# Hybrid decoder layer on 8 cores: LayerNorm weight and bias applied at the eviction of the turned rows, a split unit first in attention, 31 products ahead of the first spreading of betas

## Chip, cores, metric

One Trainium2 chip, one program on its 8 cores, all data in float32. Each core computes 64 of the 512 rows of the output. The metric is the time of the slowest core in device microseconds, the median of several executions.

## What is computed

The reference, cut to what matters (widths: D = 2048, 512 rows, 256 memory rows, heads of 128):

```python
h = layer_norm(x, ln_emb_w, ln_emb_b)                 # (v - mean) * rsqrt(var + eps) * w + b
proj = h @ w_in                                       # q, k, v, z, a, b of 8 delta-net heads;
                                                      # q, k, v of 4 stick-breaking heads; q of 4 memory heads
# delta net: q, k, v through a causal convolution over 4 rows and silu, then
g = -exp(a_log) * softplus(gdn_a + dt_bias); beta = sigmoid(gdn_b)
o_gdn = gated_delta_rule_chunked(q, k, v, g, beta)    # * silu(z), normed
o_sb  = stick_breaking_attention(q_sb, k_sb, v_sb)    # A[t,s] = sigmoid(z_ts) * prod_{s<j<t} (1 - sigmoid(z_tj))
m = layer_norm(mem, ln_mem_w, ln_mem_b)
mk, mv = split(m @ w_mem_kv)
o_mem = softmax(qm @ mk.T * scale) @ mv
h1 = layer_norm(ALPHA * h + concat(o_gdn, o_sb, o_mem) @ w_out, ln1_w, ln1_b)
# PEER: top 16 of 128 x 128 product keys for each of 8 heads, gathers of rows of u and v
out = layer_norm(ALPHA * h1 + peer_ffn(h1, ...), ln2_w, ln2_b)
```

## The kernel before

Core n holds the rows 0 to 64 (n + 1) - 1 at the end of a tile of 512 rows; the rows ahead are zeros, and its own 64 rows are the last ones. Weights come as units of 128 x 2048 (1 MB) into slots of `w_raw`, in one fixed order on SyncE's queue; a unit's load waits until its slot was used (`load_unit`, `wait_slot`). Some units are split: ScalarE writes the high part in float32r (`split_hi`, L299), VectorE or GpSimd the low part (`split_lo` L306, `split_piece` L314, `split_rest` L320), and TensorE makes three products a block, 48 a unit (`project_split`, L337). The others are plain, 16 products a unit (`project_plain`, L346; the profile shows two passes for each). `w_hi` and `w_lo` hold two units, so a high part waits for the unit two before it to be used up. Phases are divided by barriers:

- `constants`: GpSimd makes the identity, triangles and masks, alone.
- `embed`: two memory tiles and four x tiles of 128 rows are normed, turned on TensorE (16 transposes of 128 x 128 a tile, L550) and evicted as a high part (ScalarE, L592) and a low part (VectorE, L629). The weight of the memory's LayerNorm is spread by TensorE (L564), centring and weight are one instruction on VectorE (L634), scale and bias another (L642). For x, ScalarE scales (L417), GpSimd multiplies by the weight (L432), VectorE adds the bias where the row is real (L650). TensorE's order: the memory tiles, project(0), project(1), x tile 0, project(2), x tile 1, and so on to project(7); each project is 48 products with 256 columns, copied by ScalarE (L596). The low part of a unit from 2 on is shared: GpSimd takes 1408 columns, VectorE 640. The core's own normed rows are stored to `h_kept` in memory and read again in the delta stage.
- `attention`: 4 heads, each with units SQ (plain), MQ (plain), SK (split), SV (split), with 512 columns for the split ones, and the attention's own small products in between, placed by hand. The scores of the first head need SQ and SK. Copies are ScalarE's (L850).
- `delta_net`: 8 heads, units Q, K, V, Z. First the gates (small links between VectorE, ScalarE and TensorE, the run sums written to memory and read back as `log_run`), K, V and Z of head 0; then `broadcast_betas(0)` (L1105) spreads a row of betas that VectorE makes (L1447, tile squares_k), then `fill(AHEAD)`, 31 products of the next head's K and Q, then `turn(0)`, which begins with the products kk (L1200). In each turn TensorE's stream of the next head's products is laid into the waits of VectorE's chain by the table `FILLS`. A first K product of head 1 waits for the copy of head 0's Z.
- `mix_out` and `experts`: output projection, LayerNorm, routing, then 64 steps of two gathers of 128 rows and two passes on VectorE.

ScalarE's order ahead of `turn(0)` is: take K, split_hi (1, K), tanh K, square(0), take V, split_hi (1, V) at L299, exp_of_runs(0) (L1330, waits for `log_run`), exp_of_decays(0), tanh V, take Z. VectorE's `decays(0)` waits for exp_of_runs, and `columns(0)`, which makes the row of betas, comes behind it.

## Time and profile before

| | us |
|---|---|
| median of 3 runs | 1200.75 (1185.31 to 1205.04) |
| the profiled execution | 1202.64 |
| its span, on the slowest core (core 4) | 1200.9 |
| the fastest core of it (core 6) | 1175.8 |
| busy on core 4: TensorE / VectorE / ScalarE / GpSimd | 760.2 / 802.9 / 211.9 / 363.0 |

Times in the rows are microseconds from the span's start unless marked ns. A timeline's row is: start, duration, engine, line, operation, output<-input, shape, count, and in brackets the idle time ahead and what ended it. PE is TensorE, PEld its weight loads, DVE VectorE, ACT ScalarE, POOL GpSimd, SPq SyncE's queue. PEclk is the granted clock, 1.00 for 2.4 GHz and 0.50 for 1.2 GHz.

### The profile page before, as it was taken

Reading aid. Unit: us, or ns where it says so; the run is one execution under the profiler, and the core shown is the slowest. Engines: PE = TensorE matmul, PEld = TensorE weight load, DVE = VectorE, ACT = ScalarE, POOL = GpSimd, SP = SyncE. Lnnn points to the kernel's source line nnn. Section 1 sums busy time; section 2 is a strip of 40 time slices with the busy share of each in tenths; the row PEclk is TensorE's granted clock in tenths of the full one; section 3 lists DMA queues with packets and bytes.
Section 4 is the critical chain, followed back from the end, with each engine's and each line's share of the span. In section 5 each row is a group of like instructions: output and inputs, shape, how many; then the busy total and the mean of one; then the engine's idle time right before and its main releaser. Section 6 shows DMA issues by size and latency. Waiting matters only on the chain. (4 is left out here: it accounts for less than half of the span.)

```text
span 1200.9 us, 11398 instructions; the slowest of 8 cores (1175.8 to 1200.9 us)
## 1 busy us (share of the span) xinstructions
PE 760.2 (63%) x4342; PEld 634.8 (53%) x4342; DVE 802.9 (67%) x1392; ACT 211.9 (18%) x377; POOL 363.0 (30%) x238
## 2 busy tenths in 40 slices
PE   3669999999989999999999988895000000000001
PEld 1669888886778888888888665684000000000000
DVE  5992101112356776767767796689798988989777
ACT  1543212122311122120221331111010010100000
POOL 3482333214010010100101100166645648466300
PEclk9878688899989999999999999998555555555556
DMA  7528431440532314313243699499999999999994
GB/s 241 184 104 271 170 94 48 140 140 2 104 113 102 114 45 141 97 57 110 49 137 115 201 315 344 164 326 315 340 346 341 330 343 341 330 341 341 338 342 149
DMA packets 38809, 243.84 MB, mean 203 GB/s; under 512 B 4801, under 2 KB 9185, under 8 KB 9441
## 3 DMA queue, kind: packets, MB, share of 16 engines
q0 software_dynamic: 18432, 134.23, 32.9%
q1 hardware_dynamic: 16626, 107.05, 27.9%
q10 hardware_dynamic: 3696, 1.84, 0.9%
q8 instruction: 34, 0.56, 0.2%
q14 instruction: 21, 0.17, 0.1%
HBM read 242.03 MB, written 1.06 MB: 202 GB/s over the span
## 5 line engine op out<-in xcount | busy, mean ns | idle before, releaser
L1908 PE MATMUL bank<-acc,both 128*64 128x512 f32 x8 | 5.6, 862 | 358.1 <-DVE acc L2024 358.1
L1908 PEld LDWEIGHTS bank<-acc,both 128*64 128x64 f32 x8 | 1.5, 200 | 361.5 <-issue 360.9
L337 PE MATMUL bank<-act_hi,w_hi 128*128 128x512 f32 x384 | 169.3, 441 | 2.1 <-PEq L176 2.1
L337 PE MATMUL bank<-act_hi,w_lo 128*128 128x512 f32 x384 | 165.1, 430 | 0.0
L337 PE MATMUL bank<-act_lo,w_hi 128*128 128x512 f32 x384 | 164.7, 429 | 0.0
L346 PEld LDWEIGHTS bank<-act_own,w_raw 128*128 128x128 f32 x768 | 126.9, 204 | 17.1 <-issue 1.7
L346 PE MATMUL bank<-act_own,w_raw 128*128 128x64 f32 (+1 forms) x768 | 119.4, 274 | 1.3 <-PEq L176 1.3
L1671 POOL TENSOR_TENSOR inv_norm<-sq_sum,half_neg 128x5 f32<-128x5 f32 x8 | 9.6, 1202 | 325.0 <-DVE sq_sum L1437 325.0
L306 POOL TENSOR_TENSOR w_lo<-w_raw,w_hi 128x2048 fp32r<-128x2048 f32 (+1 forms) x18 | 75.4, 4187 | 66.6 <-ACT w_hi L299 66.5
L337 PEld LDWEIGHTS bank<-act_hi,w_hi 128*128 128x128 f32 x384 | 76.5, 199 | 15.2 <-issue 6.3
L2024 DVE SCALAR_TENSOR_TENSOR acc<-w_raw,weights,acc 128x2048 f32<-128x2048 f32 x35 | 82.2, 2349 | 1.2 <-DMA w_raw<-in_peer_v,expert 0.3
L337 PEld LDWEIGHTS bank<-act_hi,w_lo 128*128 128x128 f32 x384 | 76.5, 199 | 11.3 <-issue 1.0
L337 PEld LDWEIGHTS bank<-act_lo,w_hi 128*128 128x128 f32 x384 | 76.6, 200 | 10.8 <-issue 1.9
L2067 POOL DMA_INDIRECT w_raw<-in_peer_v,expert x35 | 55.9, 1598 | 43.8 <-DVE acc L2024 35.0
L299 ACT ACTIVATE w_hi<-w_raw 128x2048 fp32r<-128x2048 f32 x33 | 62.8, 1905 | 24.6 <-DMA w_raw<-in_w_mem_kv 22.6
L1517 DVE TENSOR_TENSOR inv_t<-inv_t,bank 128x512 f32<-128x512 f32 x40 | 27.5, 688 | 46.2 <-PE bank L1228 46.0
L1925 ACT ACTIVATE dots<-dots 128x4 f32<-128x4 f32 x16 | 3.3, 205 | 294.5 <-DVE w_hi_raw L2008 82.1
L2008 DVE SCALAR_TENSOR_TENSOR act_lo_raw<-act_lo_raw,h 128x2048 f32<-128x2048 f32 x21 | 48.1, 2288 | 9.9 <-DMA act_lo_raw<-in_peer_u,expert 9.8
L894 DVE COPY att_o<-bank 64x256 f32<-64x256 f32 x4 | 1.7, 416 | 78.8 <-PE bank L771 78.8
L2024 DVE SCALAR_TENSOR_TENSOR acc<-act_hi_raw,weights,acc 128x2048 f32<-128x2048 f32 x21 | 49.3, 2348 | 1.2 <-DMA act_hi_raw<-in_peer_v,expert 0.5
L1228 PEld LDWEIGHTS bank<-inv_t,v_new 128*128 128x128 f32 x320 | 42.3, 194 | 7.9 <-DVE v_new L1506 5.6
L337 PE MATMUL bank<-mem_hi,w_hi 128*128 128x256 f32 x128 | 39.8, 311 | 10.3 <-DVE mem_lo L629 6.8
(347 smaller groups left out, 1824.8 us busy)
## 6 DMA issues: line engine op xcount, KB each, us to landing
w_raw<-in_w_gdn SPq DMA_DIRECT2D x32, 1024.0 KB, 10.1
w_raw<-in_w_att SPq DMA_DIRECT2D x16, 1024.0 KB, 10.7
w_raw<-in_w_out SPq DMA_DIRECT2D x12, 1024.0 KB, 10.7
w_raw<-in_w_mem_kv SPq DMA_DIRECT2D x8, 1024.0 KB, 10.1
w_raw<-in_peer_wq SPq DMA_DIRECT2D x6, 1024.0 KB, 14.3
act_lo_raw<-in_w_out SPq DMA_DIRECT2D x4, 1024.0 KB, 11.4
act_lo_raw<-in_peer_wq SPq DMA_DIRECT2D x4, 1024.0 KB, 14.2
act_hi_raw<-in_peer_wq SPq DMA_DIRECT2D x4, 1024.0 KB, 16.9
```

Of the source, the lines that this page charges most:

```text
L299: act.activation(self.parts(c)[0], self.slot(c), ACT.Copy).then_inc(self.s_hi, 1)
L306: eng.tensor_tensor(lo[:, cols], self.slot(c)[:, cols], hi[:, cols].bitcast(F32), ALU.subtract).then_inc(self.s_lo, PIECES)
L337: mm = pe.matmul(out, w, x, start=(m == 0), stop=(m == SPLIT_MM - 1))
L346: mm = pe.matmul(out, self.slot(c)[:, k * P:(k + 1) * P], x[:, k, :], start=(k == 0), stop=(k == PLAIN_MM - 1))
L1228: mm = pe.matmul(chunk(bank[:, 5, :], n), chunk(prod, n), chunk(inv_t, n), start=True, stop=True)
L1517: dve.tensor_tensor(inv_t[:, :], inv_t[:, :], bank[:, 5, :], ALU.add).then_inc(s_xt, 1)
L1671: pool.tensor_tensor(inv_norm[:, :], sq_sum[:, :], core.half_neg[:, :], ALU.pow).then_inc(s_inv_norm, 1)
L1908: pe.matmul(bank[0:OWN, 4 + d, :], core.both[:, 0:OWN], cols(acc, d), start=True, stop=True).then_inc(s_folded, 1)
L1925: act.activation(dots[:, here], dots[:, here], ACT.Gelu).then_inc(s_gelu, 1)
L2008: dve.scalar_tensor_tensor(out=x, in0=x, scalar=1.0, in1=h1[:, :], op0=ALU.mult, op1=ALU.mult, accum_out=dots[:, e:e + 1]).then_inc(s_dot, 1)
L2024: dve.scalar_tensor_tensor(out=acc[:, some], in0=V_PLACES[e % V_SLOTS][0][:, some], scalar=weights[:, e:e + 1], in1=acc[:, some], op0=ALU. ...
L2067: pool.indirect_dma_start(tile, None, dram[table], bass.IndirectOffsetOnAxis(ap=expert[:, e:e + 1], axis=0)).then_inc(landed[e % len(place ...
```

## The change

1. `constants` is no phase of its own; GpSimd makes them at the start of `embed`.
2. `embed` is written anew. All six tiles are only normalized, `(x - mean) * rstd`, by one `tensor_scalar` on VectorE. Weight and bias come as columns `[P, 1]` of a small tensor (`ln_columns`) and are applied as scale and bias by ScalarE when it reads the turned block, twice for each block: once in float32 to a ring of four (`turned`, laid over `o_parts`), once rounded into the high part. VectorE subtracts the two (SBUF operands) for the low part. TensorE turns the memory rows in 8 pairs of blocks, project(0), project(1), then waits for all six tiles normed, and turns x by column blocks of 512 (4 transposes each), four ahead of each of the projects 2 to 5. The low parts of all units are VectorE's; GpSimd has only the powers. Three slots instead of two serve the memory units, four places the rows.
3. Rows that aren't real now hold the bias. They are masked where they would be seen: the three rows ahead of each 64 in `act_hi` and `act_lo` and those of `act_own` (`clear_edges`), a scale on the copy of the turned values in attention (four activations instead of one), and one more link on VectorE that multiplies beta by the mask.
4. The own rows are turned back on TensorE (`turn_own`, 16 transposes) and copied to `h1` by VectorE; `h_kept` goes, and with it the store, the load and a wait.
5. The high and low part of attention's first split unit (SK of head 0, `FIRST`) are made at the end of `embed`, and head 0 begins with this unit, whole, ahead of SQ and MQ.
6. In `delta_net`, `fill(AHEAD)` stands ahead of `broadcast_betas(0)`, and ScalarE's order is changed.

The diff, cut to its core:

```diff
-EARLY = RAW - 4
+EARLY = RAW - 3
-SHARED, SHARE = range(2, UNITS_MEM), 1408
...
+    def normalize(self, dve, n, x, signal):
+        m = n % self.slots
+        dve.wait_ge(self.s_rstd, n + 1)
+        dve.tensor_scalar(x, x, self.mean_var[:, m, 0:1], self.rstd[:, m, :], ALU.subtract, ALU.mult).then_inc(signal, 1)
...
+            load_rows(0)
+            load_rows(1)
+            sp.dma_start(params[:, :, :], dram["ln_columns"].rearrange("p (i k) -> p i k", i=4)).then_inc(s_params, 16)
             core.load_unit(sp, 0)
+            load_rows(2)
+            load_rows(3)
             core.load_unit(sp, 1)
...
+            sp.wait_ge(s_mem_turned, MEM_PAIRS)
+            load_rows(4)
+            load_rows(5)
+            for c in range(2, UNITS_MEM):
                 core.load_unit(sp, c)
+            sp.wait_ge(s_turned, KD)
             for c in range(UNITS_MEM, UNITS_MEM + RAW):
                 core.load_unit(sp, c)
...
+            for u in range(MEM_PAIRS):
+                turn_mem(u)
             project(0)
+            project(1)
+            pe.wait_ge(s_mem_hi, KD)
+            pe.wait_ge(s_normed, len(tiles))
+            for c in range(2, 6):
+                for k in range(4 * (c - 2), 4 * (c - 1)):
+                    turn(k)
                 project(c)
+            turn_own()
+            project(6)
+            project(7)
...
+            def mem_parts(k):
+                act.wait_ge(s_mem_turned, k // 2 + 1)
+                if k >= RING:
+                    act.wait_ge(s_mem_lo, k - RING + 1)
+                src = mem_bank(k // 2)[:, k % 2, :]
+                act.activation(mem_y(k), src, ACT.Identity, scale=weight(W_MEM, k), bias=weight(B_MEM, k)).then_inc(s_mem_y, 1)
+                act.activation(mem_hi[:, k, :], src, ACT.Identity, scale=weight(W_MEM, k), bias=weight(B_MEM, k)).then_inc(s_mem_hi, 1)
...
+                act.activation(x_y(k), x_bank(k), ACT.Identity, scale=weight(W_EMB, k), bias=weight(B_EMB, k)).then_inc(s_y, 1)
+                act.activation(core.act_hi[:, k, :], x_bank(k), ACT.Identity, scale=weight(W_EMB, k), bias=weight(B_EMB, k)).then_inc(s_x_hi, 1)
...
+            act.wait_ge(s_params, 16)
+            core.split_hi(act, 0)
+            for k in range(KD):
+                mem_parts(k)
+            core.split_hi(act, 1)
             for c in range(UNITS_MEM):
                 copy(c)
                 if c + 2 < UNITS_MEM:
                     core.split_hi(act, c + 2)
+                elif c + 2 == UNITS_MEM:
+                    core.split_hi(act, FIRST)
+                if 0 < c <= 4:
+                    for k in range(4 * (c - 1), 4 * c):
+                        x_parts(k)
...
             statistics(0)
             statistics(1)
+            normalize(0)
+            normalize(1)
+            statistics(2)
+            mem_low(range(0, 4))
+            normalize(2)
+            mem_low(range(4, 8))
+            core.split_lo(dve, 0)
+            mem_low(range(8, KD))
+            statistics(3)
+            normalize(3)
+            core.split_lo(dve, 1)
+            statistics(4)
+            statistics(5)
+            normalize(4)
+            normalize(5)
+            for c in range(2, 6):
+                core.split_lo(dve, c)
+                x_low(range(4 * (c - 2), 4 * (c - 1)))
+            clear_edges()
+            core.split_lo(dve, 6)
+            keep_own()
+            core.split_lo(dve, 7)
+            core.split_lo(dve, FIRST)
```

In attention and the delta stage:

```diff
+                if s == 0:
+                    core.project_split(pe, SK_PS, unit(s, U_SK), core.act_hi, core.act_lo)
...
-                core.project_split(pe, SK_PS, unit(s, U_SK), core.act_hi, core.act_lo, (0, SPLIT_MM // 2))
-                if s:
+                    core.project_split(pe, SK_PS, unit(s, U_SK), core.act_hi, core.act_lo, (0, SPLIT_MM // 2))
                     outputs(s - 1)
-                core.project_split(pe, SK_PS, unit(s, U_SK), core.act_hi, core.act_lo, (SPLIT_MM // 2, SPLIT_MM))
+                    core.project_split(pe, SK_PS, unit(s, U_SK), core.act_hi, core.act_lo, (SPLIT_MM // 2, SPLIT_MM))
...
-                act.activation(svt[:, :, :], blocks(SVT_PS), ACT.Copy).then_inc(s_svt_sb, 1)
+                for j in range(TB):
+                    ins = act.activation(svt[:, j, :], blocks(SVT_PS)[:, j, :], ACT.Copy, scale=core.real[:, j:j + 1])
+                ins.then_inc(s_svt_sb, 1)
...
-            core.split_hi(act, unit(0, U_SK))
...
-            core.split_lo(pool, unit(0, U_SK))
...
             project(0, Z)
+            fill(AHEAD)
             broadcast_betas(0)
-            fill(AHEAD)
...
             tanh(0, K)
+            exp_of_runs(0)
             square(0)
             take(0, V)
-            core.split_hi(act, unit(1, V))
-            exp_of_runs(0)
+            take(0, Z)
             exp_of_decays(0)
             tanh(0, V)
-            take(0, Z)
+            core.split_hi(act, unit(1, V))
...
+            link(dve.tensor_tensor(gbeta[:, :, :], gbeta[:, :, :], core.real[:, :].unsqueeze(2).to_broadcast([P, TB, GH]), ALU.mult))
```

## Rows read from the trace of the kernel before

**Rows 1.** Spans of the cores, with the mean granted clock: the slowest
```profile
core 4: 1200.9 us, clock 0.804
```

**Rows 2.** Busy time by stretch, core 4: us, PE, PEld, DVE, ACT, POOL, PEclk, DMA share, GB/s
```profile
42.50:117.00 74.50, 63.02 (x448) 61.79 (x448) 53.06 (x48) 29.58 (x37) 42.63 (x13) 0.82 0.56 181
...
767.00:1200.00 433.00, 61.70 (x280) 49.23 (x280) 374.78 (x532) 28.80 (x61) 216.20 (x129) 0.58 0.93 314
```

**Rows 3.** Waits of TensorE, core 4, first 119 us: us in total, times, longest
```profile
PE bank L550 <- DVE w_raw L634: 11.8, 1, 11.8
...
PE bank L337 <- DVE mem_lo L629: 6.8, 1, 6.8
```

**Rows 4.** Timeline of the start: GpSimd's first constant, first tile's load, both tiles' statistics
```profile
0.79 0.20 POOL L361 MEMSET ident<- 128x128 f32 x1 [0.29 <-POOLq L2161]
...
4.92 0.83 SPq L485 DMA_DIRECT2D w_raw<-in_mem  x2
...
12.21 2.47 DVE L395 BATCH_NORM_STATS2 ln_mem_stats<-w_raw 128x6 f32<-128x512 f32 x4 [12.21 <-DMA w_raw<-in_mem]
...
15.08 2.34 DVE L634 SCALAR_TENSOR_TENSOR w_raw<-w_raw,ln_mem_mean_var,bank 128x2048 f32<-128x2048 f32 x1
...
17.89 2.47 DVE L395 BATCH_NORM_STATS2 ln_mem_stats<-w_raw 128x6 f32<-128x512 f32 x4 [0.47 <-DMA w_raw<-in_mem]
```

**Rows 5.** What single instructions take: ScalarE's timeline, then groups of VectorE by shape
```profile
30.30 1.91 ACT L299 ACTIVATE w_hi<-w_raw 128x2048 fp32r<-128x2048 f32 x1 [4.98 <-DMA w_raw<-in_w_mem_kv]
32.12 3.51 ACT L592 ACTIVATE mem_hi<-bank 128x512 fp32r<-128x512 f32 x7
...
40.15 2.09 ACT L417 ACTIVATE h<-h,ln_emb_columns 128x2048 f32<-128x2048 f32 x1 [3.75 <-DVE ln_emb_columns L411]
...
55.37 0.38 ACT L596 ACTIVATE mv<-bank 128x256 f32<-128x256 f32 x1 [0.23 <-PE bank L337]
...
L2008 DVE SCALAR_TENSOR_TENSOR rows<-rows,h 128x2048 f32<-128x2048 f32 x14 | 32.1, 2290 | 10.4 <-DMA rows<-in_peer_u,expert 10.3
...
L629 DVE TENSOR_TENSOR act_lo<-bank,act_hi 128x512 fp32r<-128x512 f32 x16 | 10.2, 683 | 4.1 <-ACT act_hi L592 3.9
...
L2041 DVE TENSOR_SCALAR acc<-h,first_half 128x2048 f32<-128x2048 f32 x1 | 1.5, 1507 | 0.0
```

**Rows 6.** TensorE in the first stage: project(0)'s start, a tile's transposes, a stretch of products
```profile
42.56 0.58 PE L337 MATMUL bank<-mem_hi,w_hi 128*128 128x256 f32 x1 [6.79 <-DVE mem_lo L629]
...
95.17 2.27 PE L550 MATMUL bank<-ident,h 128*128 128x128 f32 x16
...
102.00:108.00 6.00, 6.00 (x47) 6.00 (x47) 0.94 (x2) 2.18 (x2) 1.79 (x1) 0.81 1.00 314
```

**Rows 7.** Attention: its start, its first stretch, ScalarE's copy at each head's end
```profile
118.08 1.13 PE L346 MATMUL bank<-act_own,w_raw 128*128 128x64 f32 x7 [1.30 <-PEq L176]
...
120.00:126.00 6.00, 6.00 (x34) 6.00 (x32) 1.97 (x1) 3.57 (x4) 4.61 (x2) 0.56 0.58 203
...
162.38 0.60 ACT L850 ACTIVATE sv<-bank 128x512 f32<-128x512 f32 x1 [4.31 <-PE bank L337]
...
204.40 0.60 ACT L850 ACTIVATE sv<-bank 128x512 f32<-128x512 f32 x1 [4.30 <-PE bank L337]
...
245.13 0.60 ACT L850 ACTIVATE sv<-bank 128x512 f32<-128x512 f32 x1 [3.58 <-PE bank L337]
...
281.37 0.60 ACT L850 ACTIVATE sv<-bank 128x512 f32<-128x512 f32 x1 [3.41 <-PE bank L337]
```

**Rows 8.** Start of the delta stage: a split of ScalarE, TensorE around the first spreading
```profile
327.92 1.91 ACT L299 ACTIVATE w_hi<-w_raw 128x2048 fp32r<-128x2048 f32 x1 [2.03 <-DMA w_raw<-in_w_gdn]
...
335.37 2.08 PE L1105 MATMUL bank<-squares_k,ones 128*128 128x512 f32 x2 [7.22 <-DVE squares_k L1447]
...
338.09 0.63 PE L337 MATMUL bank<-act_hi,w_lo 128*128 128x512 f32 x1
...
345.41 1.05 PE L1200 MATMUL bank<-y_kv 128*128 128x128 f32 x8
```

More of the change, by code:

```diff
@@ new lines, in embed @@
+        ln = LayerNorm(core, ctx, "ln_in", len(tiles))
+        s_filled, s_cut = sem("const_filled"), sem("const_cut")
+        s_params, s_real, s_chain = sem("params_loaded"), sem("real_loaded"), sem("dve_chain")
+        s_row, s_normed = [sem(f"rows_loaded{r}") for r in range(len(rows))], sem("rows_normed")
+        s_mem_turned, s_mem_y, s_mem_hi, s_mem_lo = (sem("mem_" + n) for n in ("turned", "weighed", "high", "low"))
+        s_turned, s_y, s_x_hi, s_x_lo = (sem("x_" + n) for n in ("turned", "weighed", "high", "low"))
@@ L477, in out_bank, with own_bank, mem_y, x_y @@
         def out_bank(c):
             return core.bank[:, BANKS + c % BANKS, 0:M]
+        def own_bank(q):
+            return core.bank[0:OWN, q, :]
+        def mem_y(k):
+            return core.turned[:, k % RING, 0:M]
+        def x_y(k):
+            return core.turned[:, k % RING, :]
+        def weight(kind, k):
+            return params[:, kind, k:k + 1]
         @block.sync
@@ L519, in _ @@
         @block.gpsimd
         def _(pool):
-            for b in range(MB):
-                ln_mem.power(pool, b)
-            for b in range(MB):
-                core.split_lo(pool, b)
-                ln.power(pool, b)
-            pool.wait_ge(s_weight, 16)
-            for b in range(TB):
-                ln.weigh(pool, b, row(MB + b), weight)
-                core.split_lo(pool, MB + b)
-                if b + 2 < TB:
-                    ln.power(pool, b + 2)
-            for c in range(len(tiles), UNITS_MEM):
-                core.split_lo(pool, c)
+            constants(core, pool, s_filled, s_cut)
@@ L553, in project, with turn @@
+            def turn(k):
+                if k >= BANKS:
+                    pe.wait_ge(s_x_hi, k - BANKS + 1)
+                for b in range(TB):
+                    mm = pe.transpose(x_bank(k)[:, b * P:(b + 1) * P], row(MB + b)[:, k * P:(k + 1) * P], core.ident[:, :])
+                mm.then_inc(s_turned, 1)
             def project(c):
                 if c == 0:
-                    pe.wait_ge(s_t_lo, 4 * MB)
+                    pe.wait_ge(s_mem_lo, KD)
                 if c >= BANKS:
@@ L559, in project @@
                 core.project_split(pe, out_bank(c), c, mem_hi, mem_lo)
-            pe.wait_ge(s_mem_weight, 16)
-            for d in range(DB):
-                mm = pe.matmul(core.bank[:, d, :], core.ones[0:1, :], mem_weight_row[:, d * COLS:(d + 1) * COLS], start=True, stop=True)
-            mm.then_inc(s_spread, 1)
-            for n in range(MB):
-                turn(n)
-            project(0)
-            for c in range(1, UNITS_MEM):
-                project(c)
-                if c <= TB:
-                    turn(MB + c - 1)
@@ L580, in _ @@
         def _(act):
-            def scale(b):
-                ln.scale(act, b, row(MB + b), row(MB + b))
-            def high_parts(n):
-                for q in range(4):
-                    u = 4 * n + q
-                    act.wait_ge(s_turned, u + 1)
-                    columns = blocks(turned(n, q))
-                    if n == OWN_TILE:
-                        act.activation(core.act_own[:, 4 * q:4 * q + 4, :], columns[:, :, P - OWN - PAD:P], ACT.Copy)
-                    act.activation(slots(n, q)[0], columns, ACT.Copy).then_inc(s_t_hi, 1)
+            def mem_parts(k):
[5 more added lines that the diff above has]
+                act.activation(mem_hi[:, k, :], src, ACT.Identity, scale=weight(W_MEM, k), bias=weight(B_MEM, k)).then_inc(s_mem_hi, 1)
@@ L617, in statistics @@
             def statistics(n):
-                kind, b = tiles[n]
-                dve.wait_ge(s_row[n % SLOTS], 16 * (n // SLOTS + 1))
-                which = ln if kind == "x" else ln_mem
-                which.statistics(dve, chain, b, row(n))
-                which.variance(dve, chain, b)
-            def low_parts(n):
-                for q in range(4):
-                    u = 4 * n + q
-                    dve.wait_ge(s_t_hi, u + 1)
-                    hi, lo = slots(n, q)
-                    dve.tensor_tensor(lo, blocks(turned(n, q)), hi.bitcast(F32), ALU.subtract).then_inc(s_t_lo, 1)
@@ L2090, in build @@
         core = Core(nc, ctx, dram)
-        constants(core)
         with ExitStack() as act_ctx:
```

273 lines of the change are left out of this document (107 added, 166 removed).

## The prediction

> **What bounds the kernel now.** I read the cores first: the slowest is core 4, with a mean granted clock of 0.804 [rows 1]. The busy shares by stage come next [rows 2]. From 767 us to the end the DMA engines are 93% busy and TensorE hardly works: the expert stage is bound by its gathers, and the change doesn't touch it. I take its length as fixed, so that whatever the earlier stages save arrives at the end one for one. Before 767 us the order of TensorE sets the end. In attention and the delta stage it is nearly always busy; in the first stage it isn't: 63 of the 74.5 us behind 42.5 us, and little of the time before. The waits of TensorE [rows 3] name what holds it there: 11.8 us for the memory rows' LayerNorm and 6.8 us for the low parts of the turned memory rows. The first project(0) starts at 42.56 us [rows 6]. A second hole stands at the start of the delta stage: 7.22 us for squares_k, the row of betas that `broadcast_betas(0)` spreads [rows 8].
>
> A number on core 4 is compared with the profiled execution's 1202.64 us. The median of the three runs, 1200.75, is 1.9 us lower; that is taken off at the end. Same, in this text, is within 2% of 1200.75, that is 1176.7 to 1224.8, about what a measurement of this kernel can tell from no change.
>
> **1. An earlier start.** The constants leave their own phase and run on GpSimd beside the loads. The first load of memory rows was issued at 4.92 us, behind that phase's barrier; GpSimd's own first memset is at 0.79 [rows 4]. I move the first load from 4.92 to about 0.8: 4.1 us. The two memory tiles then are there at about 12.21 - 4.1 = 8.1 and 17.89 - 4.1 = 13.8 us (the order of loads up to them is the same, less a small one).
>
> **2. LayerNorm of memory and project(0).** VectorE's statistics take 2.9 us a tile (15.08 less 12.21 in [rows 4]), so the second ends at 16.8. Two `normalize` of 2048 columns in SBUF, at 1.51 each [rows 5], end at 19.8; TensorE turns at once, without weight, bias and centring of full rows ahead of it. Now ScalarE: for each of 16 blocks it makes two activations with weight and bias as columns, from 256 columns in PSUM. The plain form takes 0.38, and the same engine's seven 512-column copies in 3.51 us overlap by 0.1. With two columns the 2048-wide activation takes 2.09 against 1.91 for the plain copy, 0.18 more [rows 5]. Whether this 0.18 is per instruction or per length isn't seen at 256 columns; I take it per instruction, since reading a column doesn't depend on the width. One is then 0.38 + 0.18 - 0.1 = 0.46 to 0.48, a block 0.95, sixteen 15.2 us. VectorE's subtractions lie beside that. project(0) starts at 19.8 + 0.9 (first transposes) + 15.2 + 0.5 = 36.4, against 42.56: 6.2 us sooner. Were the 0.18 per length, it would be 0.02 here, a block 0.6, and VectorE's own queue (statistics of tile 2, a normalize, one unit's low part at 2.29 [rows 5]) would be the limit, at 32.
>
> The Trainium skill, "ScalarE: Activation LUTs", section "What ACT_TABLE_LOAD costs", says that each pointer operand adds about 93 ns to an ACTIVATE whatever its width. The trace's 0.18 for two agrees at 2048 columns. By the rule the 32 activations come to some 15.7 us, half a microsecond over my sum; it speaks against a weight and bias at the eviction, which doubles the number of activations that read PSUM.
>
> **3. The rest of the stage.** project(0) and the split of unit 1 end together near 44 (36.4 + 2.9 + 0.7 + 1.5 + 2.3 on VectorE), project(1) near 49.5. All four x tiles must be normed before the first turn: statistics of 4 and 5 and two normalize end at 43.8 + 5.8 + 3.0 = 52.6, so TensorE stands 3 us. Then 16 transposes, 2.3 us from [rows 6] to 3.4 at the lower clock, and project(2) until 62. From there, at this core's 0.81, each unit costs 16 transposes (2.6) and 48 products (6.1, from 47 in 6.00 us [rows 6]): 8.75. Beside it ScalarE needs 0.4 + 1.9 + 8 x 0.68 = 7.7, and VectorE 0.68 [rows 5] and 2.3 behind it: the split of the next unit but one is there 11.0 after a unit's end, TensorE wants it at 11.4. It is a near thing: at full clock (unit 7.7) ScalarE would be the limit by half a microsecond a unit. Three units end at 88.3, turn_own with its wait for the masked edges at 92, units 6 and 7 at 104.4. Attention's TensorE starts 1.4 later, at 105.8, against 118.08 [rows 7]: 12.3 us won, part 1 and 2 in it. GpSimd's multiplications by the weight, its shares of the splits, the bias on VectorE and the store of own rows go; they were beside TensorE or are counted by the waits. The smallest that I hold possible is 5 (ScalarE at the lead in both loops and a late tile), the largest 19 (the 0.18 per length, full clock).
>
> **4. Attention with the split unit first.** The work is the same in another order. Head 0 goes from 118.08 to 162.38, 44.3 us, though it lacks the products of a head before it; head 1, with them, takes 42.0 [rows 7]. The reason is the granted clock: 0.56 on average at 120 to 126, where the plain units SQ and MQ run, near the 1.2 GHz level. SK has dense 512-column products, and its splits are made in the stage before, on engines that have time. I take 2.3 us, the difference of the two heads; bounds 0 (the clock falls as long as now) and 4.6. Against it: SK's copy now stands behind MQ's on ScalarE, and the copy of turned values becomes four with a scale, 0.4 to 0.6 us a head, behind which only `outputs` waits, half a unit later. I take 0.3 off. The beta mask adds a link of 0.2 us in front of a wait of several us for TensorE: nothing.
>
> **5. Fill before the spreading.** project(0, Z) ends at 335.37 - 7.22 = 328.15 [rows 8]. Of their own, the 31 products wait for nothing but Z's copy, some 0.3 us, last in ScalarE's order so far; the edit moves it ahead. Today L1105 and the 31 products take 345.41 - 335.37 = 10.04, the first ones near half clock (0.63 us each) because of the hole. After: start 328.45, 10.0 if nothing changes, some 8 without the hole. The betas were ready at 335.3 behind exp_of_runs, which stood behind a split waiting for the load of (1, V) at 327.92; that order is changed too, so they are ready at about 330 and are hidden by the fill. The first kk comes at 336.5 to 338.5 instead of 345.41: 6.9 to 8.9, and I take 8.5. What is late next is VectorE's chain of turn(0), as now; split_hi(1, V) moves behind but is done before its low part is asked for. If the log runs landed after the fill, ScalarE's square and the copies would be blocked behind exp_of_runs; then up to 4 us of this are lost.
>
> **Sum.** 12.3 + 2.3 - 0.3 + 8.5 = 22.8. 1202.6 - 22.8 = 1179.8; less 1.9, **1178 us**.
>
> **Rivals.**
> A. *ScalarE isn't the limit.* The 0.18 grows with length. Then project(0) starts 4.4 sooner and no later unit waits: 1178 - 5 = 1173 us. For it: two wide rows can't tell; against it: the plain copies' own fixed part is seen (0.38 at 256, 1.91 at 2048).
> B. *Loads hold the first stage.* VectorE's queue now has statistics of tile 2 in front of all low parts, and the loads bring a tile each 3 us. If the first load can't be issued at 0.8, or tile 2 lands 5 us late, ring and banks stop both engines: 5 to 7 us of part 3 go, 1184 us. For it: the second tile landed 5.7 us behind the first [rows 4].
> C. *Slower: the granted clock pays it back.* Core 4 ran heads 0 to 1 at 0.81 and the last one at full clock: 42.0 against 281.37 - 245.13 = 36.2 us [rows 7], so 5.8 lost a head. A denser first stage could keep that level for longer. Each 42 us more of it cost 5.8; from 165 us more (four heads' length, well into the delta stage) the gain of 22.8 is gone, at 300 us more the time is 1178 + 41 = 1219. Against it: the level ended by itself under TensorE's full load.
> D. *The same level doesn't appear.* The lowest run of before, 1185.31, minus 20 (no gain from part 4) is 1165 us.
>
> **Numbers.** Forecast 0.54 (its own range 1171 to 1187), A 0.15, B 0.13, C 0.06, D 0.12. Range: 1164 (D) to 1192 (B with the low bound of part 5). Faster by over 2%, below 1176.7: D, most of A and a fifth of the forecast, 0.38; slower by over 2% is not reached but by C, where it needs about 340 us more of the lower level: 0.03; the rest 0.59.
>
> **What would show it.** The first load at 0.8 us; project(0) at 36 us, with ScalarE's pairs back to back at 0.47 before it (at 0.3: A); TensorE's hole at 50 us; attention at 106; in it less than 8 us near the 1.2 GHz level; no wait at L1105's counterpart, and the first kk 8 to 10 us behind the end of project(0, Z) instead of 17. The forecast is wrong if TensorE waits over 4 us for low parts in project(2) to (7), if attention's head 0 isn't shorter than 43 us on a core at 0.81, or if the delta stage's first turn waits for VectorE.

## The result, and the profile after

The changed kernel takes 1181.06 us (median of 10 runs, 1171.41 to 1212.97) beside 1201.66 us for the kernel before (median of 10, 1184.89 to 1205.46). The ratio is 0.985, with a 95% interval of 0.978 to 0.992: about 1.5% faster, inside the 2% that the prediction called the same, and 3 us from its 1178. In later runs on another chip, side by side, it was 1161.61 against 1184.56 us, ratio 0.978 (0.971 to 0.984). The ratios leave disturbed runs out, the medians don't.

The profiled execution took 1175.18 us, 27.5 less than the 1202.64 of the one before. Its slowest core had the same mean clock as the core 4 that the prediction worked on [rows 1], so the two can be laid side by side. Spans and clocks of the cores:

```profile
core 4: 1155.9 us, clock 0.826
core 5: 1154.0 us, clock 0.828
core 6: 1173.4 us, clock 0.804
core 7: 1173.5 us, clock 0.804
```

Four instructions cut the run: the first product of project(0) in the first stage, the start of attention (ScalarE's table load, L830), ScalarE's first copy of the delta stage (L1349), and the first kk of head 0 (L1182). "Attention's length" is the way from the second to the third, "gap" the way from the third to the fourth.

| us | before, core 4 | after, core 7 | won | forecast |
|---|---|---|---|---|
| project(0) starts | 42.56 | 34.89 | 7.7 | 6.2 |
| attention starts | 118.0 | 102.4 | 15.6 in all | 12.3 in all |
| attention's length | 179.1 | 174.3 | 4.8 | 2.0 |
| gap at the delta stage's start | 48.3 | 40.4 | 7.9 | 8.5 |
| first kk to the end | 855.5 | 856.4 | -0.9 | 0 |
| sum (the spans) | 1200.9 | 1173.5 | 27.4 | 22.8 |

The start, timeline of SyncE and VectorE, core 7:

```profile
0.80 0.87 SPq L473 DMA_DIRECT2D w_raw<-in_mem  x2
...
9.52 2.47 DVE L381 BATCH_NORM_STATS2 ln_in_stats<-w_raw 128x6 f32<-128x512 f32 x4 [9.52 <-DMA w_raw<-in_mem]
...
12.39 2.46 DVE L381 BATCH_NORM_STATS2 ln_in_stats<-w_raw 128x6 f32<-128x512 f32 x4
...
15.26 1.34 DVE L397 TENSOR_SCALAR w_raw<-w_raw,ln_in_mean_var,ln_in_columns 128x2048 f32<-128x2048 f32 x1
17.04 1.35 DVE L397 TENSOR_SCALAR w_raw<-w_raw,ln_in_mean_var,ln_in_columns 128x2048 f32<-128x2048 f32 x1 [0.44 <-POOL ln_in_columns L392]
```

The load goes out 4.12 us sooner than in [rows 4], yet the first tile is there only 2.7 sooner (9.52 against 12.21). The second one has no wait in its row: it had landed by 12.39, 5.5 sooner than before. Core 7 is the latest of its eight here: in their mean the first statistics begin at 7.3 us, against 11.2 in the kernel before, 3.9 sooner.

ScalarE's work, the same core: the table load and the split of unit 0, then evictions, pairs of 256 columns and one of 512:

```profile
16.40 1.28 ACT L302 ACT_TABLE_LOAD   x1 [16.40 <-DMA w_raw<-in_w_mem_kv]
17.70 1.91 ACT L302 ACTIVATE w_hi<-w_raw 128x2048 fp32r<-128x2048 f32 x1
19.66 0.56 ACT L559 ACTIVATE turned<-bank,ln_params 128x256 f32<-128x256 f32 x1
20.12 0.56 ACT L560 ACTIVATE mem_hi<-bank,ln_params 128x256 fp32r<-128x256 f32 x1
20.57 0.56 ACT L559 ACTIVATE turned<-bank,ln_params 128x256 f32<-128x256 f32 x1
21.02 0.57 ACT L560 ACTIVATE mem_hi<-bank,ln_params 128x256 fp32r<-128x256 f32 x1
...
51.48 0.78 ACT L569 ACTIVATE turned<-bank,ln_params 128x512 f32<-128x512 f32 x1 [0.57 <-PE bank L517]
52.16 0.77 ACT L570 ACTIVATE act_hi<-bank,ln_params 128x512 fp32r<-128x512 f32 x1
```

What counts is the distance of the starts, since neighbours overlap: 0.45 us, a block of two 0.90. The prediction had 0.95. At 512 columns the distance is 0.66 to 0.68. TensorE's first transposes run at 18.5 us; the first eviction stands behind the split of unit 0, until 19.66.

TensorE's waits in the first 103 us (in total, times, longest), beside [rows 3]:

```profile
PE bank L509 <- DVE w_raw L397: 18.5, 1, 18.5
PE bank L331 <- DVE mem_lo L606: 6.6, 1, 6.6
PE bank L509 <- ACT mem_hi L560: 2.8, 3, 1.2
PE bank L517 <- DVE w_raw L397: 2.1, 1, 2.1
PE bank L331 <- PEq L174: 1.3, 1, 1.3
PE bank L533 <- DVE act_own L624: 1.1, 1, 1.1
PE bank L331 <- DVE w_lo L308: 0.2, 1, 0.2
```

The transposes wait for ScalarE (mem_hi) three times, and project(0) 6.6 us for the last low part, which follows ScalarE's last block. In the x loop this core hardly waits: 0.2 us for a unit's low part. From project(0) to attention's border TensorE waited 11.2 us in the kernel before (7.7 for x tiles behind VectorE's bias at L650, 2.0 and 1.5 for low parts of units) and waits 3.4 now; that is nearly all of the 8.0 us won there. Two windows, the second attention's first 30 us (busy PE, PEld, DVE, ACT, POOL, then PEclk, DMA share, GB/s):

```profile
42.50:101.00 58.50, 54.92 (x421) 53.58 (x419) 39.31 (x60) 36.85 (x46) 2.12 (x2) 0.86 0.59 189
...
102.00:132.00 30.00, 29.53 (x147) 25.45 (x148) 5.84 (x6) 8.42 (x13) 6.35 (x5) 0.81 0.38 104
```

TensorE is busy for 94% of the rest of the first stage, 85% before [rows 2]. And the clock that stood at 0.56 where attention began [rows 7] is 0.81 throughout these 30 us. The delta stage's start, ScalarE and TensorE, beside [rows 8]:

```profile
304.08 0.26 ACT L1312 ACTIVATE exp_run<-log_run 128x64 f32<-128x64 f32 x1 [2.57 <-DMA log_run<-run_rows]
...
308.77 0.22 ACT L1284 ACTIVATE pre_z<-bank 128x64 f32<-128x64 f32 x1 [2.29 <-PE bank L340]
...
309.05 0.50 PE L331 MATMUL bank<-act_hi,w_hi 128*128 128x512 f32 x1 [0.31 <-ACT pre_z L1284]
...
316.26 1.02 PE L1087 MATMUL bank<-squares_k,ones 128*128 128x512 f32 x2
...
317.11 1.05 PE L1182 MATMUL bank<-y_kv 128*128 128x128 f32 x8
```

The 31 products wait 0.31 us for Z's copy, the spreading (L1087) for nothing. exp_of_runs, moved forward, now waits 2.57 us for the load of the log runs; that delays no one on this core. VectorE writes the row of betas in time:

```profile
309.88 0.69 DVE L1429 TENSOR_TENSOR squares_k<-ident,col 128x512 f32<-128x512 f32 x1
```

It is ready at 310.6, 1.8 us behind the end of project(0, Z) (308.7), and TensorE comes to it at 316.3.

### The profile page after: what moved, and what is told of

It is laid out like the page before. It is cut to its first block and busy times, and to the rows that moved or that the text cites. A ratio compares the mean times of both kernels' runs of the same rounds, so it can differ in the third digit from the quotient of the medians.

```text
span 1173.5 us, 11454 instructions; the slowest of 8 cores (1151.6 to 1173.5 us)
## 1 busy us (share of the span) xinstructions
PE 748.4 (64%) x4350; PEld 627.2 (53%) x4350; DVE 789.5 (67%) x1421; ACT 228.3 (19%) x421; POOL 308.7 (26%) x225
## 5 line engine op out<-in xcount | busy, mean ns | idle before, releaser
L331 PE MATMUL bank<-act_hi,w_lo 128*128 128x512 f32 x384 | 164.6, 429 | 0.0
L340 PEld LDWEIGHTS bank<-act_own,w_raw 128*128 128x128 f32 x768 | 123.5, 198 | 15.8 <-issue 0.2
L340 PE MATMUL bank<-act_own,w_raw 128*128 128x64 f32 (+1 forms) x768 | 115.9, 267 | 0.0
L331 PEld LDWEIGHTS bank<-act_lo,w_hi 128*128 128x128 f32 x384 | 76.1, 198 | 10.2 <-issue 1.4
L2048 POOL DMA_INDIRECT w_raw<-in_peer_v,expert x35 | 59.3, 1694 | 49.9 <-DVE acc L2005 42.2
L1499 DVE TENSOR_TENSOR inv_t<-inv_t,bank 128x512 f32<-128x512 f32 x40 | 27.5, 688 | 45.7 <-PE bank L1210 45.6
L308 POOL TENSOR_TENSOR w_lo<-w_raw,w_hi 128x2048 fp32r<-128x2048 f32 x9 | 40.9, 4545 | 40.6 <-ACT w_hi L302 40.6
L1210 PEld LDWEIGHTS bank<-inv_t,v_new 128*128 128x128 f32 x320 | 41.7, 191 | 7.4 <-DVE v_new L1488 5.1
L1200 PE MATMUL bank<-inv,low_t 128*128 128x128 f32 x320 | 45.1, 285 | 0.8
```

The source lines that it names most:

```text
L308: eng.tensor_tensor(lo, self.slot(c), hi.bitcast(F32), ALU.subtract).then_inc(self.s_lo, PIECES)
L331: mm = pe.matmul(out, w, x, start=(m == 0), stop=(m == SPLIT_MM - 1))
L340: mm = pe.matmul(out, self.slot(c)[:, k * P:(k + 1) * P], x[:, k, :], start=(k == 0), stop=(k == PLAIN_MM - 1))
L1200: mm = pe.matmul(chunk(bank[:, 2, :], n), chunk(low_t, n), chunk(inv, n), start=True, stop=True)
L1210: mm = pe.matmul(chunk(bank[:, 5, :], n), chunk(prod, n), chunk(inv_t, n), start=True, stop=True)
L1499: dve.tensor_tensor(inv_t[:, :], inv_t[:, :], bank[:, 5, :], ALU.add).then_inc(s_xt, 1)
```

## The experiments

Each is read by stage: whole runs differ by more than one edit does. "The changed kernel" in these comparisons is its profiled execution above, and a second one on another chip where that is said. A core is called full when its attention ran at full clock, and low when it ran at 0.81.

**Spreading first again.** TensorE's order alone is undone.

```
             project(0, Z)
-            fill(AHEAD)
             broadcast_betas(0)
+            fill(AHEAD)
```

> The changed kernel with TensorE's spreading of the first row put back ahead of the 31 products of head 2; ScalarE's new order is kept. Read from the end of attention (the copy into v_new of 32x512 at the delta stage's start) to the first product of head 0's turn (the first kk). Theory: in the changed kernel the wait of the products is already short because exp_of_runs comes sooner on ScalarE; here TensorE stands 4 to 5 us behind the end of project(0, Z) until the row is ready, and the 31 products (some 7 us) then start that much later, so the stretch grows from 40.4 us to 43 to 45. Rival: the order on ScalarE alone carries nothing and the whole of the 7.9 us comes back (48.3). Second rival: ScalarE's order carries all, and the stretch stays within 1 us of 40.4.

The gap is 42.6 to 44.9 us on the eight cores, mean 44.2, against 39.5 to 41.1, mean 40.5, in the changed kernel (37.9 to 41.4, mean 40.4, in its second execution). The stretch is as expected, and neither edit carries the part alone. But the wait is 1.9 us on all eight cores and not 4 to 5. TensorE's timeline, core 0:

```profile
286.66 0.39 PE L331 MATMUL bank<-act_hi,w_hi 128*128 128x512 f32 x1
286.89 0.39 PE L331 MATMUL bank<-act_lo,w_hi 128*128 128x512 f32 x1
...
294.43 2.07 PE L1087 MATMUL bank<-squares_k,ones 128*128 128x512 f32 x2 [1.88 <-DVE squares_k L1429]
295.52 1.41 PE L331 MATMUL bank<-act_hi,w_hi 128*128 128x512 f32 x1
...
297.16 0.63 PE L331 MATMUL bank<-act_hi,w_lo 128*128 128x512 f32 x1
297.58 0.63 PE L331 MATMUL bank<-act_hi,w_hi 128*128 128x512 f32 x1
```

and the same core in windows:

```profile
292.00:294.00 2.00, 0.55 (x5) 0.41 (x4) 1.90 (x8) 1.16 (x3) 0.00 (x0) 0.84 1.01 422
294.00:300.40 6.40, 5.97 (x14) 4.11 (x14) 3.14 (x7) 2.16 (x3) 0.98 (x2) 0.52 0.79 273
300.40:305.00 4.60, 4.60 (x29) 4.05 (x28) 0.00 (x0) 0.00 (x0) 0.00 (x0) 1.00 0.18 40
```

A wait of 1.88 us costs 3.7: TensorE's granted clock falls to half (1.2 GHz) just then and stays there while the next products run, whose starts lie 0.42 us apart instead of 0.23. All eight cores spend 3.4 or 6.8 us at half clock there, none does in the changed kernel. The kernel before shows the same behind its wait of 7.22 us (windows, core 4):

```profile
330.00:335.40 5.40, 0.04 (x1) 0.04 (x1) 5.12 (x15) 1.37 (x3) 1.38 (x1) 0.50 1.00 376
335.40:339.40 4.00, 4.00 (x8) 2.48 (x9) 2.57 (x6) 0.26 (x1) 2.17 (x2) 0.50 0.24 64
339.40:345.40 6.00, 6.00 (x35) 5.24 (x34) 0.00 (x0) 0.00 (x0) 0.00 (x0) 0.99 0.01 3
```

**ScalarE's order alone undone**: exp_of_runs behind the split of (1, V), Z's copy last.

> The changed kernel with ScalarE's order of before at the delta stage's start (exp_of_runs behind the high part of unit (1, V), the copy of Z last); TensorE's products still stand ahead of the spreading. Theory: the products wait for the copy of Z out of its bank, which now comes last on ScalarE, 7 us behind project(0, Z)'s end, so the stretch from the end of attention to the first kk is 46 to 49 us: nearly all of the 7.9 us come back. Rival: the products hide the row's preparation whatever ScalarE's order, and it stays within 1.5 us of 40.4.

45.9 to 48.7 us, mean 47.5: 7.0 come back. TensorE's wait, core 0:

```profile
PE bank L331 <- ACT pre_z L1284: 4.7, 1, 4.7
```

Products put ahead of the spreading gain nothing as long as the copy that frees Z's bank comes last on ScalarE. The wait is 4.7 and not 7, most of the rest is clock: all eight cores spend 6.8 to 10.2 us at half clock behind it, none does in the changed kernel.

**SK third again in attention.** The split in the first stage stays.

```
-                if s == 0:
-                    core.project_split(pe, SK_PS, unit(s, U_SK), core.act_hi, core.act_lo)
...
                 core.project_plain(pe, MQ_PS, unit(s, U_MQ), own)
+                if s == 0:
+                    core.project_split(pe, SK_PS, unit(s, U_SK), core.act_hi, core.act_lo)
```

> The changed kernel with head 0's units in attention in the order SQ, MQ, SK, SV again; the high and low part of its SK are still made in the first stage. Read: granted clock of every core in the 30 us from attention's start, and attention's length. Theory: TensorE's first 15 us of attention are again the thin products of 12 columns' worth of work, the granted clock falls to 0.50 for some 14 us on several of the cores as in the kernel before (cores 0, 1, 4 and 5 there), and attention is 2 to 5 us longer (174.3 becomes 176 to 179 on a core at 0.81). Rival 1: the first stage's denser end keeps the clock, whatever the order: no core falls, and attention's length stays within 1 us. Rival 2: the clock falls as before but the length doesn't change, as ScalarE's and VectorE's part of head 0 hides it.

Five of the eight cores fell, three didn't, in one and the same execution (cores 1 and 0, windows):

```profile
102.00:116.00 14.00, 14.00 (x65) 13.52 (x65) 4.63 (x1) 3.14 (x5) 4.51 (x1) 0.53 0.37 100
...
98.00:116.00 18.00, 16.68 (x107) 15.01 (x107) 4.64 (x1) 4.33 (x6) 5.08 (x3) 1.00 0.66 232
```

Attention takes 164.7 to 164.8 us on the five and 158.3 to 158.4 on the three. So the order is worth 6.3 to 6.4 us where the clock falls and nothing where it doesn't. In the kernel before, four of eight cores fell (0, 1, 4 and 5). In the eight profiled executions with SK first and the new first stage (the changed kernel twice, the two delta edits above, and four that follow) none of 64 cores did near attention's start. (Three low cores in them fell for 6.8 us later, in the middle of attention, and took 176.7 to 178.9 us.) My expectation's "12 columns' worth" was loose: the plain units' products are 64 columns wide.

**Copies in place of the column operands.** ACT.Copy at all 32 pairs; LayerNorm's weight and bias of memory and x are left out.

```
-act.activation(mem_y(k), src, ACT.Identity, scale=weight(W_MEM, k), bias=weight(B_MEM, k))
+act.activation(mem_y(k), src, ACT.Copy)
```

> The changed kernel with ACT.Copy in place of Identity with two column operands at all 32 pairs of the first stage: this leaves out LayerNorm's weight and bias of memory and x. Theory: the two operands cost 0.18 us on each instruction, whatever its width, so a pair of 256 columns falls from 0.90 us to 0.5 to 0.6, a pair of 512 from 1.32 to 0.9 to 1.0. project(0) then starts 4 to 5 us sooner (30 to 31 us instead of 34.9), the hole of 2.1 us ahead of the first x transposes grows to 4 to 5 us, as VectorE's last normalize is unmoved, and attention starts 1 to 4 us sooner: more on the cores at full clock than on those at 0.81. Rival: the columns are free and the eviction's length is the read of the bank; then the pairs stay at 0.85 to 0.90, and neither project(0) nor attention moves by over 0.5 us.

ScalarE's timeline, core 1:

```profile
18.92 0.38 ACT L560 ACTIVATE mem_hi<-bank 128x256 fp32r<-128x256 f32 x1
19.18 0.39 ACT L559 ACTIVATE turned<-bank 128x256 f32<-128x256 f32 x1
...
48.30 0.59 ACT L570 ACTIVATE act_hi<-bank 128x512 fp32r<-128x512 f32 x1
48.78 0.60 ACT L569 ACTIVATE turned<-bank 128x512 f32<-128x512 f32 x1
```

Starts lie 0.26 us apart instead of 0.45, and 0.48 instead of 0.66: 0.18 to 0.19 per instruction at either width, as at 2048 columns in [rows 5]. The theory holds in that. This answers the open choice of the prediction's step 2. The Trainium skill, "ScalarE: Activation LUTs", section "What ACT_TABLE_LOAD costs", puts one pointer operand at about 93 ns whatever the width; with 0.18 to 0.19 us for two, these rows agree.

My sizes in this expectation missed, though. project(0) starts at 30.2 to 31.5 us against 32.9 to 34.9, in the medians 2.6 sooner and not 4 to 5: VectorE's queue (three waits of ScalarE for mem_lo, 1.28, 0.28 and 1.23 us) is close behind. And attention starts at 91.9 to 94.7, median 93.3, against 98.2 to 102.9, median 99.8, on the 34 full cores with the changed first stage: 6.5 sooner, not 1 to 4. Laying core 0 of the changed kernel beside core 1 here: 1.4 less waiting for the own columns (2.2 to 0.8), 1.1 less for a unit's low part (1.6 to 0.5), and a mean granted clock of 1.00 instead of 0.96 in the x loop. At full clock ScalarE is the limit of the x loop too. Part of the gain is the clock: cores that spent no time at half clock from 45 us on went from project(0) to attention in 61.7 to 62.3 us here and in 64.8 to 65.0 in the changed kernel, some 2.7 apart.

**Constants in their own phase again.**

> The changed kernel with GpSimd's constants in a phase of their own ahead of the first stage, as before. Read: issue of the first load and start of attention (98.2 to 102.9 us on the 28 undisturbed cores of the runs so far with this first stage, median near 100.3). Theory (step 1 of the prediction): the first load goes out at 4.5 to 5 us instead of 0.8, every later step of the first stage follows its rows, and attention starts 3.7 to 4.1 us later, near 104.3. Rival: the rows' way in isn't on the path (ScalarE's table load and GpSimd's late constants are), and attention starts less than 2 us later.

The first load goes out at 4.51 us. The first tile's statistics begin at 9.8 to 11.5 instead of 6.3 to 9.5, project(0) at 36.5 to 38.0 instead of 32.9 to 34.9 (medians 37.2 and 33.7: 3.4), attention on six full cores at 101.8 to 103.8, median 102.5: 2.7 us later. The load is issued 3.7 us later here, and the first statistics begin 3.6 later in the mean (10.7 against 7.1 over both executions of the changed kernel), so the way in passes on nearly all of it. The 0.7 us between project(0) and attention is the scatter of the clock: by the time that a core spends at half clock from 45 us on, that way takes 64.6 to 65.2 us (none), 65.6 to 66.4 (3.4 us), 67.3 (6.8) or 68.8 (10.2), in both kernels alike, and four of the six cores here had none against four of twelve. The part is real, and worth some 3.4 us at the same clock.

**The delta order alone, in the kernel before.**

> The kernel before with the delta stage's new order alone (products of head 2 ahead of the spreading, exp_of_runs and the copy of Z sooner on ScalarE). Read: end of attention to the first kk, 47.8 to 50.7 us before (median 48.7), 39.4 to 41.1 in the changed kernel. Theory: the part stands by itself, so the stretch is 40 to 42 us here, start of attention and its length unmoved. Rival: some of the 8 us comes from the freed load of h_kept and the scaling by real in the changed kernel, which this one lacks, and the stretch stays at 44 or more.

Seven cores show 39.4 to 41.7 us: the part stands by itself, and the ratio to before, 0.9943 (0.9921 to 0.9964), is most of it. Core 3 shows 46.9. There the load of the log runs came later still (ScalarE's timeline):

```profile
324.26 0.26 ACT L1330 ACTIVATE exp_run<-log_run 128x64 f32<-128x64 f32 x1 [4.01 <-DMA log_run<-run_rows]
```

and what followed on TensorE (windows, core 3):

```profile
328.00:336.00 8.00, 7.69 (x27) 6.63 (x27) 5.02 (x14) 3.32 (x5) 0.98 (x2) 0.50 0.95 313
```

The squares and the copy of pre_kv stand behind exp_of_runs on ScalarE, TensorE waited 1.2 us for the squares, and the clock fell. It is close to the mishap that step 5 of the prediction named ("blocked behind exp_of_runs"), but it comes ahead of the products and not behind them, and costs 6 us and not 4. In the changed kernel exp_of_runs waits 1.3 to 2.6 us on the eight cores (0.9 to 3.1 in its second execution) and 2.6 to 4.0 on seven here, where the load of h_kept goes ahead of the log runs; whether that load is the reason wasn't tested. The run shows one thing more of attention, which it doesn't edit: three of its low cores kept the clock near attention's start and took 174.8 to 175.1 us, two fell and took 179.3 and 179.4. On a low core the fall costs some 4.4 us.

**SK alone, in the kernel before**: its split at the first stage's end, its products first.

> The kernel before with head 0's SK alone moved: split at the first stage's end, its products first in attention. Read: attention's length on cores at full clock in it, which in the kernel before is 164.6 us on the two that fell to half clock near its start and 158.9 on the four that didn't; in the changed kernel 158.3 to 158.4 on all six. Theory: the first units of head 0 are enough to hold the clock, so every core that is not at 0.81 shows 158.4 and none falls to 0.50 in the first 30 us. Rival 1: the fall hangs on how TensorE stood in the first stage, which is that of before here, and some cores show 164 again. Both: the start of attention stays at 111 to 118 us, 0 to 1 us later for the added split.

A ratio of 1.000 (0.998 to 1.002), and a theory that fell. Seven of eight cores go to half clock, most of them sooner than before, but for 3.4 to 6.8 us instead of 13.7. TensorE and GpSimd, core 0:

```profile
117.46 0.77 PE L337 MATMUL bank<-act_hi,w_hi 128*128 128x512 f32 x1 [4.86 <-PEq L176]
...
112.03 4.50 POOL L306 TENSOR_TENSOR w_lo<-w_raw,w_hi 128x2048 fp32r<-128x2048 f32 x1 [5.42 <-ACT w_hi L299]
```

In this kernel the low part of SK is GpSimd's. It begins when TensorE has nearly ended the stage, and the stage's end waits for it: 4.9 us instead of 1.3. The clock falls in that hole: the seven cores that fell waited 4.2 to 7.1 us at the border, the one that kept its clock, core 4, 2.0. Attention is 159.8 to 160.9 us on the six full cores, between 158.3 and 164.6, and its start is at 114.7 to 120.9, median of the full cores 117.2, against 113.45 with the first stage of before: what the order saves, the hole costs. Its gap is shorter than before's, 44.9 to 48.2 us, though nothing there was edited: four of its cores spent no time at half clock at the delta stage's start, where all eight of before spent 3.4 to 6.8 us. What decides that isn't settled. Part 4 pays in the changed kernel, where the low part is VectorE's and the border costs 1.3 us. That the split made in time is what it needs is argued from this hole; the new first stage with a late split wasn't run.

**One instruction a bank.** The high part is copied from the weighed block, one block behind, so that one instruction of each pair has no column operands, and a bank is free after one instruction.

```
+            def mem_high(k):
+                act.wait_ge(s_mem_y, k + 1)
+                act.activation(mem_hi[:, k, :], mem_y(k), ACT.Copy).then_inc(s_mem_hi, 1)
...
+                for k in some:
+                    weigh(k)
+                    if k > some[0]:
+                        high(k - 1)
+                high(some[-1])
```

> The changed kernel with the high parts of the first stage made by ACT.Copy from the weighed block in SBUF, one block behind, in place of a second Identity with two column operands; nothing is left out. Each bank is free after one instruction. Theory (the two operands cost 0.18 us an instruction, as the version without them showed: starts 0.27 apart at 256 columns and 0.48 at 512 instead of 0.45 and 0.66): a pair takes 0.72 instead of 0.90 and 1.14 instead of 1.32, project(0) starts 2 to 3 us sooner, and attention starts 3 to 4 us sooner, at 96 to 97.5 us in the median, half of the 7 us that the version without columns gained. Rival: the copy must wait for the write before it on its own engine, or reads SBUF slower, and the pair stays within 0.1 us of what it was: attention moves by less than 1 us.

ScalarE's timeline, core 0:

```profile
21.62 0.55 ACT L558 ACTIVATE turned<-bank,ln_params 128x256 f32<-128x256 f32 x1
22.07 0.41 ACT L562 ACTIVATE mem_hi<-turned 128x256 fp32r<-128x256 f32 x1
22.37 0.56 ACT L558 ACTIVATE turned<-bank,ln_params 128x256 f32<-128x256 f32 x1
```

A block takes 0.75 us instead of 0.90, one of 512 columns 1.19 instead of 1.32, a little more than the 0.72 and 1.14 expected. It was run again beside the changed kernel, both on one chip:

> The changed kernel again, nothing edited, as the neighbour of the next run and of the runs of the kernel before on the same chip. By the steps measured so far against the kernel before: attention starts 14 to 16 us sooner, its length is 0.5 (cores that kept the clock) or 4.8 to 6.3 us shorter (cores that fell to half of it), the delta stage's first kk 8 to 9 us nearer to attention's end; the time is 22 to 28 us below that of before. If the 28 us of the two profiled executions were luck of their cores, it is 15 to 20.

> The kernel of e8_copy_behind again, beside the changed kernel on the same chip. Theory: attention starts 3 to 4 us sooner than in the changed kernel, and no later stage gives it back (attention 158.3 us at full clock, delta start 39.2 to 41.2 us), so the time is 2 to 4 us lower. Rival: the last stage, whose DMA queues are full and whose length went from 404.6 to 415.7 us over the cores and runs so far, takes it back, and the two agree within 1 us.

1184.56 us before (11 runs), 1161.61 changed (7 runs), 1158.11 with the copy one behind (6 runs). The changed kernel's 23 us are in the first of its two ranges. The second kernel is 3.5 us lower in the medians, as expected, but the ratios to before, 0.9775 and 0.9772, have intervals some 0.013 to 0.015 wide, and don't tell the two apart: that it is faster as a whole isn't shown. The stages do: project(0) starts at 31.8 to 33.2 us (median of 16 cores 32.7, against 33.7 of 16), attention at 96.1 to 99.3 (median of ten full cores 97.5, against 99.8). That is 2.3 us, less than the 3 to 4 expected; attention at full clock (158.2 to 158.4) and gap (37.9 to 41.1) are unmoved.

## Why the prediction came out near

1178 us against 1181, with the sign and the place of each part right. That it is so near is in part luck: on the two cores that it can be checked on the change won 27.4 us, 4.6 more than its sum of 22.8, and in the ten-run medians 20.6. By its steps:

**Step 1, the earlier start: mis-sized, by little.** The step said 4.1 us. The load went out at 0.80 as forecast. The first row landed only 2.7 us sooner on this core, 3.9 in the mean of eight; with the constants' phase put back, project(0) starts 3.4 us later for 3.7 us of issue. The second tile was there by 12.39, forecast for 13.8.

**Step 2, project(0) at 36.4: right in kind, 1.5 us late.** ScalarE is the limit and two column operands cost 0.18 us per instruction, as chosen; the copies without them show it at two more widths. The first pair starts at 19.66, where the sum gives 20.7, since the tiles came sooner and a normalize takes 1.35, not 1.5; it would have started sooner still, but for ScalarE's table load and split of unit 0, which the step left out. The 32 starts lie 0.45 apart, not 0.47, which is another 0.8. The condition for rival A, pairs at 0.3, didn't come. Core 4 before and core 7 after flatter the result a little: over eight cores project(0) starts at 40.4 and 33.8, 6.6 sooner, near the forecast 6.2.

**Step 3, the rest of the first stage: too small by 1.9.** From project(0) to attention 75.5 us became 67.5, where 69.4 were forecast. Most of it is the stretch from the first x transpose to the end of project(2): 7.7 us instead of 9.4, as the 0.81 level began only at 58.2 us. The hole before it is 2.1 us and not 3, project(0) and (1) took 0.7 more, their first 5 us at half clock. The three units behind took 26.1 us, 26.3 forecast, turn_own ended 3.4 behind the third, 3.7 forecast. At 0.81 TensorE is the limit, as worked out, though the step's 11.0 for a split adds up to 10.7. Its remark that ScalarE would lead "by half a microsecond a unit" at full clock is borne out in kind: at equal clock the lead is worth some 2.7 us to a full core. The dips to half clock, 0.7 to 4 us a core, it didn't foresee. How the some 12 us won beside the constants divide between the single edits of the new first stage wasn't tested.

**Step 4, attention: the right mechanism, a mean taken of two cases.** The step said 2.3, less 0.3; core 7 against core 4 gives 4.8. A core falls to half clock there or it doesn't. Where it fell, not falling is worth 6.3 us at full clock and some 4.4 at 0.81; the rest of the change is worth about half a microsecond (158.9 to 158.4). Core 4 was one that fell. The step took the difference of heads 0 and 1 for the price, but head 0, which lacks the products of a head before it, should be shorter than head 1. It is now: 39.2 us on core 7, where 44.3 were, with 42.0 for head 1 in both. The step's upper bound of 4.6 was the size. It named the split made ahead "on engines that have time"; in the kernel before GpSimd didn't have it, and there the part gave nothing.

**Step 5, fill before the spreading: right, 0.6 over.** 8.5 forecast; 7.9 on these two cores, 8.6 in the mean of eight (49.1 to 40.5), and 8.8 between two cores with the same 3.4 us at half clock at the stage's start (core 4 before, core 6 after). The row of betas comes 1.8 us behind project(0, Z), as the step has it (330 against 328.15), and the first kk 8.4 behind, where 8 to 10 were forecast. Both edits are needed: TensorE's order gives 3.7 of it, ScalarE's 7.0; each is what is lost without it, so they don't add up. The step's reading that the first products run slow "because of the hole" was the right one, and it is the larger part where the hole is short.

**Rivals.** *A* falls on core 7 (pairs at 0.45). *B* would need 5 to 7 us lost to loads; past the first tile VectorE waited 1.1 us for one. *C*, slower, didn't come: the 0.81 level stood on two cores in both kernels, on core 4 before from 77 to 237 us (with stretches at half clock in it), on core 7 after from 58 to 218. It came some 19 us sooner, lasted the same 160 us, and ended some 60 us ahead of attention's end. *D* is seen: with no core low in most runs of the later chip, the median is 1161.6, and there the kernel before is lower by as much. The level moves both kernels, which is why the two profiled cores, both at 0.804, had to be compared with each other.

**Where the 27.5 of the profiles stand.** The ten-run medians say 20.6, the later chip 22.9. Before's slowest core had both the 0.81 level and the fall at attention, the costliest mix. The last stage adds its own scatter: from the first expert row to the end, cores took 401.2 to 415.7 us in all profiled runs. It goes with the chip, not with an edit: the medians of the four runs on one chip (the two delta edits, SK third, the copies) are 411.9 to 413.3, those of the eight others 404.7 to 408.0, kernels of both kinds among them. Between these two cores it took 0.9 us back. What remains between 20.6 and 27.5 isn't settled beyond that.

## What to carry to other kernels

Price a wait of TensorE by what runs behind it: a wait of 1.9 us cost 3.7, as the clock fell with it. So look at the granted clock after every hole, and at the end of a stage ask which engine finishes last and whether that work could be given to another.

Where an order is changed on one engine, look for the copy on another that frees the buffer it writes: here either edit alone left 4 to 7 of 8 us unwon. And where one step of a sum has two states, forecast the states, not their mean.

## What the runs showed of the hardware

- Time at half clock behind a hole is dear and differs from core to core in one execution. Up to 20 us behind the delta stage's start, cores spent none, 3.4 or 6.8 us of it, and in the kernels with the new first stage and the new order the gap was then 37.9, 39.2 to 39.5 or 40.4 to 41.4 us (worked out from the granted clock of windows of 2.5 us). 3.4 to 6.8 us of it are left on nearly all cores of the changed kernel, behind a wait of 2.2 us at the stage's border: by these gaps, an estimate of 1.5 to 3 us still to be had.
- The first row was in use 5.0 to 8.7 us behind a load issued at 0.8 us (16 cores of the changed kernel), and 5.3 to 7.0 us behind one issued at 4.5 (8 cores). The means are 6.3 and 6.2, and 6.3 in the kernel before, issued at 4.9: a load issued sooner lands sooner by as much, but cores differ by over 3 us in one execution, so a landing is read over cores.
- The clock fell to half behind a run of thin products too, TensorE shown busy since the border's 1.3 us: with SQ and MQ first in attention (products of 64 columns), 13 of 24 cores in three executions then spent 13.7 us at 1.2 GHz; with the unit of 512 columns first and the same 1.3 us ahead, none of 64 did.
- Back to back with column operands, ScalarE's instructions start 0.45 us apart at 256 columns and 0.66 at 512; without them 0.26 and 0.48; a plain copy from SBUF, 0.30 and 0.52, is no faster than one from PSUM.
